# Output products moved from between two projection tiles to directly ahead of a later pair's scores

## The edit

A pair counts as late when its number is below the number of pairs minus `AHEAD` minus 3. Late output products leave `between` and stand in `behind`, right ahead of the scores. What takes them out of PSUM on ScalarE and VectorE follows one step later for late pairs (`evicted`). The other pairs stay as they were, so that one step handles the last late pair and the first other pair together.

```diff
+        def stands_late(name, q):
+            return 0 <= q < len(attention_units(name)) // 2 - AHEAD[name] - 3
+
+        def evicted(name, p):
+            pair, q = pair_of(name), p - AHEAD[name] - 1
+            return [pair(at)[1] for at, late in ((q - 1, True), (q, False))
+                    if pair(at) and stands_late(name, at) == late]
...
                 def between(p):                       # TensorE
-                    if pair(p - ahead - 1):
-                        outputs(pair(p - ahead - 1))
+                    q = p - ahead - 1
+                    if pair(q) and not stands_late(name, q):
+                        outputs(pair(q))
 
                 def behind(p):
-                    attended = pair(p - ahead - 1)
-                    if attended and attended[1]["diff"]:
-                        sub_square(attended[1])
+                    q = p - ahead - 1
+                    for u in evicted(name, p):
+                        if u["diff"]:
+                            sub_square(u)
+                    if pair(q) and stands_late(name, q):
+                        outputs(pair(q))
                     if pair(p):
                         scores(pair(p))
...
                 def between(p):                       # ScalarE
-                    attended, normed = pair(p - ahead - 1), pair(p - ahead - 2)
-                    if attended:
-                        out_hi(attended[1])
-                    if normed and normed[1]["diff"]:
-                        sub_high(normed[1])
+                    for u in evicted(name, p):
+                        out_hi(u)
+                    for u in evicted(name, p - 1):
+                        if u["diff"]:
+                            sub_high(u)
 
                 def behind(p):
-                    attended = pair(p - ahead - 1)
-                    if attended and attended[1]["diff"]:
-                        sub_scale(attended[1])
+                    for u in evicted(name, p):
+                        if u["diff"]:
+                            sub_scale(u)
...
-                    attended, normed = pair(p - ahead - 1), pair(p - ahead - 2)
-                    if attended and not attended[1]["diff"]:
-                        out_lo(attended[1])
-                    if normed and normed[1]["diff"]:
-                        sub_scale(normed[1])
+                    for u in evicted(name, p):        # VectorE, between(p)
+                        if not u["diff"]:
+                            out_lo(u)
+                    for u in evicted(name, p - 1):
+                        if u["diff"]:
+                            sub_scale(u)
...
-                    normed = pair(p - ahead - 2)
-                    if normed and normed[1]["diff"]:
-                        sub_low(normed[1])
+                    for u in evicted(name, p - 1):    # VectorE, behind(p)
+                        if u["diff"]:
+                            sub_low(u)
```

## The program it belongs to

```python
# layer 1: differential heads (6), a root-mean-square norm on each head's output
p = softmax(where(causal, q @ k.T * scale, NEG))          # two maps per head
o = einsum('bhqk,bhke->bqhe', p[:, :, 0] - lam * p[:, :, 1], v)
o_self = _rmsnorm(o, subln) * (1.0 - lam_init)
# layer 2: 12 causal softmax heads; layers 1 and 2: 4 heads over the memory
# layer 3: stick-breaking, 16 heads
attn = exp(log_sigmoid(z) + later)                        # later: reversed running sum
# layer 4: forgetting attention, 16 heads: softmax(q @ k.T * scale + fcum[t] - fcum[s])
x = x + concatenate([o_self, o_mem], axis=-1) @ w_out     # every layer, then its MLP
```

## Baseline

| what | value |
|---|---|
| time, median of 3 runs | 1176.01 us (1175.79 to 1176.63) |
| profiled execution, its own time | 1175.98 us |
| its span in the trace | 1174.2 us |
| TensorE matmul busy | 1154.3 us (98%) |
| VectorE busy | 893.1 us (76%) |
| ScalarE busy | 757.8 us (65%) |
| granted TensorE clock | 9 tenths or more in all 40 slices |
| VectorE busy, first layer, 76 to 108 us | 30.11 of 32.00 us |
| VectorE busy, second layer, 338 to 370 us | 26.74 of 32.00 us |
| VectorE busy, fourth layer, 930 to 962 us | 24.82 of 32.00 us |
| TensorE idle ahead of output products, on the ScalarE copy | 3.0 us in 7 waits |

### One profiled run, no edit

How to read it: one execution, slowest core, us unless ns; L and a number is a source line. 1 busy time by engine, 2 the same in 40 slices (tenths; PEclk the granted TensorE clock), 3 DMA queues, 4 the chain that set the end, 5 groups by cost and what they waited for, 6 DMA issues and landing times.

```text
span 1174.2 us, 26850 instructions
## 1 busy us (share of the span) xinstructions
PE 1154.3 (98%) x9150; PEld 1086.4 (93%) x9150; DVE 893.1 (76%) x1491; ACT 757.8 (65%) x1373; POOL 340.5 (29%) x303
## 2 busy tenths in 40 slices
PE   9999999999999999999999999999999999999998
PEld 8888999999998999999998779999889978999987
DVE  7788777666578877756659979999556776899964
ACT  7766655444565755554557878888556666988852
POOL 3320355300012245522302205555000310455500
PEclk9999999999999999999999999999999999999999
DMA  9554566655655466665654445666745643566673
GB/s 327 176 156 140 178 197 197 197 188 192 215 157 161 147 197 197 198 214 187 203 183 132 139 143 182 197 197 202 228 159 170 241 148 126 187 201 197 202 218 105
DMA packets 64056, 216.64 MB, mean 185 GB/s; under 512 B 7777, under 2 KB 10993, under 8 KB 63985
## 3 DMA queue, kind: packets, MB, share of 16 engines
q1 hardware_dynamic: 63808, 215.17, 56.7%
q10 hardware_dynamic: 176, 0.54, 0.2%
HBM read 211.47 MB, written 1.06 MB: 181 GB/s over the span
## 4 chain that ended last, share of the span: by engine, by line
PE 82%; DVE 10%; ACT 3%; issue 2%; POOL 1%; DMA 1%; SPq 0%; DVEq 0%; POOLq 0%; ACTq 0%
PE bank L785 16%; PE bank L786 16%; PE bank L787 16%; PE bank L712 4%; PE bank L714 4%; PE bank L713 4%; PE bank L661 3%; DVE w_lo L1601 3%; PE bank L663 3%; PE bank L662 3%; PE bank L590 2%; PE bank L591 2%; PE bank L596 1%; PE bank L915 1%; PE bank L932 1%
## 5 line engine op out<-in xcount | busy, mean ns | idle before, releaser
L1601 DVE TENSOR_TENSOR w_lo<-raw,w_hi 128x1024 fp32r<-128x1024 f32 x386 | 505.5, 1318 | 75.1 <-ACT w_hi L1139 73.8
L1139 ACT CAST w_hi<-raw 128x1024 fp32r<-128x1024 f32 x386 | 402.1, 1046 | 239.5 <-PE bank L787 100.9
L785 PE MATMUL bank<-h_hi,w_hi 128*128 128x256 f32 x1184 | 326.9, 276 | 0.4
L786 PE MATMUL bank<-h_lo,w_hi 128*128 128x256 f32 x1184 | 325.6, 275 | 0.0
L787 PE MATMUL bank<-h_hi,w_lo 128*128 128x256 f32 x1184 | 325.6, 275 | 0.0
L785 PEld LDWEIGHTS bank<-h_hi,w_hi 128*128 128x128 f32 x1184 | 227.3, 192 | 1.4 <-DVE h_lo L1675 1.2
L786 PEld LDWEIGHTS bank<-h_lo,w_hi 128*128 128x128 f32 x1184 | 227.3, 192 | 0.1
L787 PEld LDWEIGHTS bank<-h_hi,w_lo 128*128 128x128 f32 x1184 | 227.3, 192 | 0.0
L785 PE MATMUL bank<-a_hi,w_hi 128*128 128x256 f32 x544 | 150.1, 276 | 1.2 <-DVE a_lo L1675 1.1
L786 PE MATMUL bank<-a_lo,w_hi 128*128 128x256 f32 x544 | 149.6, 275 | 0.0
L787 PE MATMUL bank<-a_hi,w_lo 128*128 128x256 f32 x544 | 149.6, 275 | 0.0
(11 more groups left out here) (222 smaller groups left out, 2107.7 us busy)
## 6 DMA issues: line engine op xcount, KB each, us to landing
raw<-in_w_up_sb SPq DMA_DIRECT2D x44, 512.0 KB, 3.4
raw<-in_w_up_fox SPq DMA_DIRECT2D x44, 512.0 KB, 3.5
raw<-in_w_up_a SPq DMA_DIRECT2D x32, 512.0 KB, 3.5
raw<-in_w_down_a SPq DMA_DIRECT2D x32, 512.0 KB, 4.6
raw<-in_w_up_b SPq DMA_DIRECT2D x32, 512.0 KB, 3.4
raw<-in_w_down_b SPq DMA_DIRECT2D x32, 512.0 KB, 4.7
raw<-in_w_in_sb SPq DMA_DIRECT2D x24, 512.0 KB, 3.7
raw<-in_w_in_fox SPq DMA_DIRECT2D x24, 512.0 KB, 3.5
```

The costliest lines, as they stand in the source:

```text
L785: nc.tensor.matmul(dst, w_hi[:, slot, w], in_turns(src_hi[:, at + k, :]), start=begin, stop=False)
L786: nc.tensor.matmul(dst, w_hi[:, slot, w], in_turns(src_lo[:, at + k, :]), start=False, stop=False)
L1139: nc.scalar.copy(w_hi[:, slot, 0:k * P], raw[:, slot, 0:k * P]).then_inc(hi_ready, 1)
L1601: nc.vector.tensor_tensor(w_lo[:, slot, 0:k * P], raw[:, slot, 0:k * P], w_hi[:, slot, 0:k * P].bitcast(f32), ALU.subtract).then_inc(lo_re ...
```

## Measured

New time over old: 1.0045, so close to no change.

| what | before | after |
|---|---|---|
| time, median | 1176.12 us (5 runs, 1175.79 to 1176.63) | 1181.63 us (5 runs, 1181.20 to 1181.64) |
| profiled execution, its own time | 1175.98 us | 1181.64 us |
| its span | 1174.2 us | 1179.9 us |

The kernel became slower: ratio 1.0045, 95% interval 1.0034 to 1.0057. The page of the kernel after: span, busy time of the engines, granted clock in 40 slices.

A forecast was written before the change was run, and what follows sets the result against it. Where the change acts it took TensorE as the limit, paying for switches between two kinds of matmul. Gains of 1.6, 0.9 and 0.8 us against a 3.5 us stall sum to +0.2, so 1176.2 us, range 1173.6 to 1178.6.

The forecast's parts named there:

- The stall, 3.5 us: First layer's last moved pair: the second sum-of-squares product waits on TensorE for ScalarE's root of the first, costing 3.5 us.
- Stall of 3.5 us, with scores behind it: Same step of the first layer: 3.5 us was the whole price counted against the gains, with scores following the wait.
- The first gains 0.8 us: First layer: moved pairs of output products, put directly ahead of the scores, save 0.20 us each, 0.8 us in all.
- the discount made for the full VectorE in the third layer: Third layer: 0.6 us and some weight waiting might be saved, but with VectorE busy 28.73 of 29.00 us, 0.9 counted.
- Third layer, 0.9 us: Third layer: moved pairs and less waiting for transposed weights gain 0.9 us, allowing for a nearly full VectorE.
- Second and fourth layer, 0.8 us each: Second and fourth layer: nothing else near its limit, so eight moved pairs at 0.20 us gain 1.6 us together.

The follow-up runs named there:

- the second execution: The changed kernel run once more with no edit: 1182.40 us against 1176.26 for the kernel before (ratio 1.0052).

## Review

### Why the prediction was right on the stall and wrong on the total

The forecast was no change, 1176.2 us: gains of 1.6 us in the second and fourth layer, 0.9 in the third and 0.8 in the first, against one stall of 3.5 us in the first. The change measured 1181.63 us against 1176.12, and its main cause is the stall that was named, with a slow clock behind it that was not: where the order returns to the old one (the join), two sums of squares of differential heads share a step and a PSUM bank, and the second waits for ScalarE's root of the first. TensorE fell back by 5.79 us there. With the second sum moved to another bank, and nothing else undone, the kernel took 1176.03 us. What a stretch costs is read below as the time by which TensorE's instructions fall behind the same ones of the kernel before.

- **The stall, 3.5 us:** right in cause and about right in size. TensorE was idle for 3.67 us, because ScalarE first waited 2.46 us for VectorE and rounded weights for 1.04 us. The reason for taking 3.5 us and not the 4.1 us between sum and root in the kernel before, that VectorE would have less to do, did not show: the root was done 4.14 us after the first sum's start (99.72 to 103.86), as against 4.13 before. The idle time is shorter because the first sum itself takes 0.60 us of it, so that the figure came out close is partly luck.
- **"Stall of 3.5 us, with scores behind it" as the whole price:** this step failed. The idle time also brought the clock down to half: the projection matmuls behind it started 0.21 instead of 0.11 us apart, for 3.4 us in one execution and longer in another. With the wait filled by matmuls of no use (1180.03 us) the stall stayed and the clock stayed full, and TensorE lost 4.17 us at that place instead of 5.79 in the first execution and 7.11 in the second: the clock cost 1.62 and 2.94 us. The Trainium skill ("TensorE: Matmul & The Clock Gate", section "Terms") puts the penalty at the throttled time times the missing share of the clock, by which 3.4 us at half clock would cost an estimated 1.7 us; the 1.62 us measured agree. By the same rule the 6.8 us of the second execution would cost an estimated 3.4 us, more than the 2.94 measured; some 0.5 us of them lay within the wait itself.
- **"The first gains 0.8 us", four pairs at 0.20 us:** wrong. With the stall removed and every pair still moved, the first layer cost 1.19 us. Part of the gain was not there to be had: the 0.20 us per pair was read in the fourth layer, where products have 64 columns. The two pairs of memory heads moved in the first layer have that form too, and the first of them gained 0.19 or 0.20 us in all four traces (between 60.20 and 70.10 us of the kernel before). The two pairs of differential heads have products of 128 columns, and the kernel before pays nothing on the way into these (0.11 us, as between any two projection matmuls), only the 0.08 us on the way out (timeline of TensorE, kernel before, first layer):

```profile
78.86 0.28 PE L663 MATMUL bank<-h_hi,w_lo 128*128 128x256 f32 x1
78.97 0.60 PE L951 MATMUL bank<-pt_buf,v_tok 128*128 128x256 f32 x2
...
79.55 0.36 PE L661 MATMUL bank<-h_hi,w_hi 128*128 128x256 f32 x1
79.74 0.28 PE L662 MATMUL bank<-h_lo,w_hi 128*128 128x256 f32 x1
```

The rest of the gain, and more, went into waits in that layer, of TensorE on VectorE's probabilities and outputs and on ScalarE's copies. VectorE was busy for 30.11 of 32.00 us there before the change; the discount made for the full VectorE in the third layer belonged to the first as well. Part of the 1.19 us may be scatter: with nothing moved in that layer another execution lost 0.42 us there, and up to the join the four traces with all pairs moved lie between a gain of 0.19 and a loss of 0.42 us.

- **Third layer, 0.9 us:** wrong. It lost 0.24 us (0.22 to 0.26 in five traces). The waits on transposed weights fell from 1.7 to 0.6 us, but TensorE waited 1.3 us for VectorE to empty projection tiles.
- **Second and fourth layer, 0.8 us each:** right. They gained 0.74 and 1.18 us; over the five traces 0.46 to 0.78 and 0.61 to 1.18.
- **The opening:** not foreseen and not of the change. The first trace lost 1.31 us before any moved instruction, by a late landing of the memory input; five executions of four kernels lost between -0.11 and 1.31 us there.

In sum the first trace has 1.31 (the opening) - 0.16 (the first layer up to the join) + 4.17 (the stall, with the second sum) + 1.62 (the clock) + 0.40 (the rest of that layer) - 0.74 + 0.24 - 1.18 (the other three) = 5.66 us. The split between stall and clock rests on one trace of each kernel. Against the forecast's sum of +0.2 us the clock adds 1.62, the opening 1.31, the third layer 1.14, the moves in the first layer 1.04 and the stall 0.67, while the second and fourth layer gave 0.32 more: the clock is the largest of these, but no single one explains the miss. The idle time of the stall itself stood in the forecast.

Why the sums may not simply overlap: the Trainium skill ("PSUM — Partial Sum Buffer", section "PSUM bank collisions raise a hardware error") says that TensorE's writes and another engine's reads in one bank, on the same partitions and at the same time, are an error, even at other addresses. That ties the second half of the bank to ScalarE's reading of the first; no run here shows the error. The kernel's semaphore waits a little longer than that reading: it ended at 103.41 us (102.94 + 0.47), the root at 103.86.

### What to carry to other kernels

When work moves from one step of a software pipeline to the next for some items only, look at the step where old and new order meet: there two items share the step, and every wait that used to have a whole step of slack (here 8 us) has none. Price a TensorE stall of some microseconds by the clock behind it too, not by its idle time alone. Count gains on the busiest engine only where the next engine has room: of four layers the two with a nearly full VectorE gave nothing back. And before a gain read in one place is multiplied by the number of items moved, read the rows of each kind of item: two of the four pairs in the first layer had at most half of that gain to give.

### What the runs showed of the hardware

The same stall of 3.67 and 3.68 us in two executions of one kernel cost 1.6 and 2.9 us of clock: half clock held for 3.4 us in one, and for some 6.8 us, from within the wait to about 109.6 us, in the other. A stall's price through the clock is not one number. It agrees with this that the granted clock over whole executions was 0.997 to 0.998 in the five runs of the first measurement (median 1181.63 us) and 0.996 to 0.997 in the four of the second (1182.40 us).

Between projection matmuls starts are 0.11 us apart. Going into products of 64 columns costs about 0.10 us more (351.05 to 351.25 us in the changed kernel), going into products of 128 columns nothing (78.86 to 78.97 us in the kernel before), and coming back costs 0.08 to 0.10 us after either (79.55 to 79.74 us, 948.03 to 948.24). That the number of columns is the reason was not tested. From products into scores there was next to no gap: four products took 0.49 us between starts, and the four ahead of the scores 0.53.
